# The dilated stage in pairs of a large and a small step, with two homes for the large steps' turned probabilities

### Which function is being tuned?

```python
def banded_window_attn(q, k, v, dilation, n_w, slopes):   # gathered_window_attn: the same for new tokens
    ...
    scores = jnp.where(valid[None, :, None, None], scores + bias[None, None], -jnp.inf)
    m = jnp.max(scores, axis=-1)
    p = jnp.exp(scores - m[..., None])
    s = jnp.sum(p, axis=-1)
    o = jnp.einsum('bnhgqk,bnkhd->bnqhgd', p, vv.astype(jnp.float32))
    ...

def odd_mixer(x, pos, hist, w_in, b_in, w_group, scale, w_out, b_out):
    proj = x @ w_in + b_in
    u, q, k, v = jnp.split(proj, [C_WIDTH, C_WIDTH + D_QKV, C_WIDTH + 2 * D_QKV], axis=-1)
    ...
    if hist is None:
        parts = [banded_window_attn(q, k, v, d, w // d, slopes) for w, d in D_BRANCHES]
    else:
        k_all = jnp.concatenate([k_cache, k], axis=1)
        v_all = jnp.concatenate([v_cache, v], axis=1)
        parts = [gathered_window_attn(q, k_all, v_all, n_hist, d, w // d, slopes) for w, d in D_BRANCHES]
    y_d = combine_branches(parts).reshape(Bn, T, D_QKV)
    ...
    mix = jnp.concatenate([y_c, y_d], axis=-1) @ w_out + b_out
```

### Which lines change?

Steps 2p and 2p + 1 become a pair p. TensorE's loop over pairs has two turns of the large step, the values of the two steps before, all other turns of the pair, and then scores; the scores of the next pair but one lie in two places. In an even pair the turns and values of a sequence and two pieces of scores of the next follow, in an odd one its third piece. PTB is doubled and moves from the raw-weight buffer to two slots of the split weights; the output projection's weights use the two other slots, its first two tiles are split near the stage's end and its next two are loaded before the wait for the last step. Outputs of odd steps use bank 6, which they share with the sequences' scores.

```diff
-PER_SEQ = STEPS_D // DEC_BATCH
+PAIRS = STEPS_D // 2
...
-        PTB = at("PTB", [P, 16, P], F32, o_wr)
+        PTB = at("PTB", [P, 2, 16, P], F32, o_ws + 2 * 8192)
...
+        def slot(t):
+
+            return (t + (2 if t >= T_OOUT else 0)) % NSLOT
...
-            return PTL if m % 2 else PTB
+            return PTL if m % 2 else PTB[:, m // 2 % 2, :, :]
...
-        def new_tokens(m):
-
-            seq = []
-            if m == STEPS_D - 1:
-                seq.append(("turn", DEC_BATCH - 1))
-            elif m % PER_SEQ == 0 and m:
-                if m < STEPS_D:
-                    seq.append(("turn", m // PER_SEQ - 1))
-            elif m > PER_SEQ and m % PER_SEQ in (1, 2) and m < STEPS_D:
-                seq.append((("values", "output")[m % PER_SEQ - 1], m // PER_SEQ - 1))
-            if m == STEPS_D:
-                seq += [("values", DEC_BATCH - 1), ("output", DEC_BATCH - 1)]
-            return seq
+        def turns_first(p):
+
+            b, odd = divmod(p, 2)
+            return [("d", 2 * p, 0), ("d", 2 * p, 1)] + ([("output", b - 1)] if odd and b else [])
+
+        def turns_second(p):
+
+            b, odd = divmod(p, 2)
+            return ([("d", 2 * p, e) for e in range(2, len(parts_d(2 * p)))]
+                    + [("d", 2 * p + 1, e) for e in range(len(parts_d(2 * p + 1)))]
+                    + ([("s", b - 1, e) for e in range(3)] if b and not odd else []))
 
         turn = {}
-        for m in range(STEPS_D + 1):
-            if m < STEPS_D:
-                for e in range(len(parts_d(m))):
-                    turn["d", m, e] = len(turn)
-            for what, b in new_tokens(m):
-                for e in range(3 if what == "turn" else 1):
-                    turn[("s", b, e) if what == "turn" else (what, b)] = len(turn)
+        for p in range(PAIRS):
+            for key in turns_first(p) + turns_second(p) + ([("values", p // 2 - 1)] if p and p % 2 == 0 else []):
+                turn[key] = len(turn)
+        for key in [("s", DEC_BATCH - 1, e) for e in range(3)] + [("values", DEC_BATCH - 1), ("output", DEC_BATCH - 1)]:
+            turn[key] = len(turn)
...
-            sp.wait_ge(od_evac, STEPS_D)
             for t in range(T_OOUT + 2, T_OOUT + 4):
                 weight(t)
+            sp.wait_ge(od_evac, STEPS_D)
...
-                if m >= 2:
-                    act.wait_ge(od_mm, m - 1)
+                if m >= 4 or m == 3:
+                    act.wait_ge(od_mm, m - 1 if m % 2 else m - 3)
...
-            d_exp(0)
-            d_exp(1)
-            act.wait_ge(w_split, T_OOUT + 2)
-            for m in range(STEPS_D):
-                b, phase = divmod(m, PER_SEQ)
-                n = len(parts_d(m))
-                for e in range(min(2, n)):
-                    d_turned(m, e)
-                if m + 2 < STEPS_D:
-                    d_exp(m + 2)
-                if phase == 3:
+            for m in range(3):
+                d_exp(m)
+            for p in range(PAIRS):
+                b, odd = divmod(p, 2)
+                for e in range(2):
+                    d_turned(2 * p, e)
+                if odd and b:
+                    s_output(b - 1)
+                if p + 1 < PAIRS:
+                    d_exp(2 * p + 3)
+                for e in range(2, len(parts_d(2 * p))):
+                    d_turned(2 * p, e)
+                for e in range(len(parts_d(2 * p + 1))):
+                    d_turned(2 * p + 1, e)
+                if b and not odd:
+                    for e in range(3):
+                        s_turned(b - 1, e)
+                if p + 2 < PAIRS:
+                    d_exp(2 * p + 4)
+                if odd:
                     s_exp(b)
-                for e in range(2, n):
-                    d_turned(m, e)
-                if phase == 3 and b + 1 < DEC_BATCH:
-                    q_block_diag(b + 1)
-                new_tokens_step(m)
-            act.wait_ge(pt_mm, turn["s", DEC_BATCH - 1, 2] + 1)
+                    if b + 1 < DEC_BATCH:
+                        q_block_diag(b + 1)
+                elif b:
+                    s_scaled(b - 1)
+            for e in range(3):
+                s_turned(DEC_BATCH - 1, e)
             mix_high(0)
             mix_high(1)
-            new_tokens_step(STEPS_D)
+            s_scaled(DEC_BATCH - 1)
+            s_output(DEC_BATCH - 1)
...
-                    if g == 2 and j < 2:
-                        w_high(T_OOUT + j)
...
-                dve.tensor_copy(Y[:, 4 + c, qb * P:qb * P + P], bank(7, P)).then_inc(od_evac, 1)
+                dve.tensor_copy(Y[:, 4 + c, qb * P:qb * P + P], bank(7 - m % 2, P)).then_inc(od_evac, 1)
...
+            d_norm(1)
+            d_scores(3)
             dve.wait_ge(bs_in, 32)
-            for m in range(STEPS_D):
-                b, phase = divmod(m, PER_SEQ)
-                if m:
-                    d_output(m - 1)
-                if b and phase == 1:
+            for p in range(PAIRS):
+                b, odd = divmod(p, 2)
+                if p + 1 < PAIRS:
+                    d_norm(2 * p + 2)
+                if p:
+                    d_output(2 * p - 2)
+                    d_output(2 * p - 1)
+                if b and not odd:
                     s_weight(b - 1)
-                if m + 1 < STEPS_D:
-                    d_norm(m + 1)
-                if m + 3 < STEPS_D:
-                    d_scores(m + 3)
-                if phase < 3:
-                    s_scores(b, phase)
+                if p + 1 < PAIRS:
+                    d_norm(2 * p + 3)
+                if p + 2 < PAIRS:
+                    d_scores(2 * p + 4)
+                for e in ((2,) if odd else (0, 1)):
+                    s_scores(b, e)
+                if p + 2 < PAIRS:
+                    d_scores(2 * p + 5)
+                if p == PAIRS - 2:
+                    for j in range(2):
+                        w_high(T_OOUT + j)
+            d_output(STEPS_D - 2)
...
-                if m:
-                    pe.wait_ge(od_evac, m)
+                if m >= 2:
+                    pe.wait_ge(od_evac, m - 1)
+                if m % 2:
+                    pe.wait_ge(ss_taken, 3 * (m // 4) + (2 if m % 4 == 1 else 3))
                 for kb in range(nk):
                     for h in range(2):
-                        last = pe.matmul(PS[h * HD:h * HD + HD, 7, 0:P], VD[:, kb, (2 * c + h) * HD:(2 * c + h) * HD + HD],
+                        last = pe.matmul(PS[h * HD:h * HD + HD, 7 - m % 2, 0:P], VD[:, kb, (2 * c + h) * HD:(2 * c + h) * HD + HD],
...
+                if 2 * b + e // 2:
+                    pe.wait_ge(od_evac, 4 * b + 2 * (e // 2))
...
-            for m in range(3):
+            for m in range(4):
                 d_scores(m)
-            for m in range(STEPS_D):
-                b, phase = divmod(m, PER_SEQ)
-                n = len(parts_d(m))
-                for e in range(min(2, n)):
-                    d_turn(m, e)
-                if m:
-                    d_values(m - 1)
-                for e in range(2, n):
-                    d_turn(m, e)
-                new_tokens_step(m)
-                if m + 3 < STEPS_D:
-                    d_scores(m + 3)
-                if phase < 3:
-                    s_scores(b, phase)
+            for p in range(PAIRS):
+                b, odd = divmod(p, 2)
+                for e in range(2):
+                    d_turn(2 * p, e)
+                if odd and b:
+                    s_output(b - 1)
+                if p:
+                    d_values(2 * p - 2)
+                    d_values(2 * p - 1)
+                for e in range(2, len(parts_d(2 * p))):
+                    d_turn(2 * p, e)
+                for e in range(len(parts_d(2 * p + 1))):
+                    d_turn(2 * p + 1, e)
+                if b and not odd:
+                    for e in range(3):
+                        s_turn(b - 1, e)
+                if p + 2 < PAIRS:
+                    d_scores(2 * p + 4)
+                if odd:
+                    s_scores(b, 2)
+                else:
+                    s_scores(b, 0)
+                    if b:
+                        s_values(b - 1)
+                    s_scores(b, 1)
+                if p + 2 < PAIRS:
+                    d_scores(2 * p + 5)
+            d_values(STEPS_D - 2)
             d_values(STEPS_D - 1)
-            new_tokens_step(STEPS_D)
+            for e in range(3):
+                s_turn(DEC_BATCH - 1, e)
+            s_values(DEC_BATCH - 1)
+            s_output(DEC_BATCH - 1)
```

More of the change, by code:

```diff
@@ L487, in _, with rest @@
         def _(pool):
-            def rest(slot, raw, hi):
+            def rest(place, raw, hi):
                 pool.wait_ge(w_hi, hi)
-                pool.tensor_tensor(WS[:, slot, 1, :], WR[:, raw, :], WS[:, slot, 0, :].bitcast(F32),
+                pool.tensor_tensor(WS[:, place, 1, :], WR[:, raw, :], WS[:, place, 0, :].bitcast(F32),
                                    ALU.subtract).then_inc(w_split, 1)
             def one(t):
```

(18 more changed lines are left out.)

### Where does the old version spend its time?

The page is one execution under the profiler, slowest core; times in us unless marked ns, Lnnn a source line. Parts: engine busy times, 40 slices in busy tenths (PEclk is TensorE's granted clock), DMA queues, the critical chain, the costliest instruction groups (busy, mean ns, idle before and its releaser), DMA issues.

```text
span 2534.0 us, 39501 instructions
## 1 busy us (share of the span) xinstructions
PE 2446.9 (97%) x16054; PEld 2339.0 (92%) x16054; DVE 895.0 (35%) x2027; ACT 652.0 (26%) x1358; POOL 505.2 (20%) x254
## 2 busy tenths in 40 slices
PE   8999999999999999999999888899999999999997
PEld 8888998999999999998999555798999999999996
DVE  3555525322222222325224755435322322322324
ACT  1223315121121121124100556524122122022023
POOL 2111215221221221224211000124311311311310
PEclk9999999999999999999999999999999999999998
DMA  5200412232232232232211757442232232232221
GB/s 180 68 17 26 122 34 67 75 125 65 76 124 66 75 124 66 74 124 69 70 34 67 257 217 260 151 45 75 84 105 77 86 101 77 88 99 77 88 83 71
DMA packets 77269, 240.12 MB, mean 95 GB/s; under 512 B 25184, under 2 KB 42208, under 8 KB 69344
## 3 DMA queue, kind: packets, MB, share of 16 engines
q1 hardware_dynamic: 60480, 167.65, 19.6%
q10 hardware_dynamic: 16688, 71.05, 9.7%
HBM read 224.78 MB, written 81.71 MB: 121 GB/s over the span
## 4 chain that ended last, share of the span: by engine, by line
PE 66%; issue 21%; POOL 5%; DVE 4%; ACT 2%; DMA 1%; SPq 0%; POOLq 0%; DVEq 0%; ACTq 0%
PE PS L1299 57%; POOL WS L491 5%; PE PS L1328 1%; PE PS L1344 1%; ACT SMB L729 1%; PE PS L1605 1%; PE PS L1579 1%; PE PS L1644 1%; PE PS L1380 1%; PE PS L1618 1%; PE PS L1593 1%; PE PS L1405 1%; PE PS L1423 0%; DMA WR<-in_w 0%; ACT PTB L738 0%
## 5 line engine op out<-in xcount | busy, mean ns | idle before, releaser
L1299 PE MATMUL PS<-XS,WS 128*128 128x384 f32 (+1 forms) x8208 | 1388.1, 328 | 25.3 <-DVE XS L846 10.9
L1299 PEld LDWEIGHTS PS<-XS,WS 128*128 128x128 f32 x8208 | 1357.5, 189 | 41.1 <-issue 23.0
L491 POOL TENSOR_TENSOR WS<-WR,WS 128x1024 fp32r<-128x1024 f32 x178 | 435.1, 2445 | 1888.7 <-DVE WS L861 1059.7
L1299 PE MATMUL PS<-HID,WS 128*128 128x384 f32 (+1 forms) x4608 | 766.8, 326 | 4.1 <-DVE X L1071 2.6
L1299 PEld LDWEIGHTS PS<-HID,WS 128*128 128x128 f32 x4608 | 758.2, 188 | 6.7 <-DVE X L1071 4.3
L670 ACT ACTIVATE RT<-PS 128x384 f32<-128x384 f32 (+1 forms) x192 | 90.9, 473 | 1102.5 <-PE PS L1299 1102.5
L1052 DVE TENSOR_TENSOR HID<-ST,HID 128x384 fp32r<-128x384 f32 (+1 forms) x192 | 107.9, 562 | 611.5 <-ACT HID L676 611.5
L1071 DVE TENSOR_TENSOR X<-X,PS 128x384 f32<-128x384 f32 (+1 forms) x336 | 178.4, 531 | 399.7 <-PE PS L1299 399.6
L674 ACT ACTIVATE ST<-RT 128x384 f32<-128x384 f32 (+1 forms) x192 | 97.6, 508 | 7.8
L676 ACT ACTIVATE HID<-ST 128x384 fp32r<-128x384 f32 (+1 forms) x192 | 97.7, 509 | 6.0
L504 POOL TENSOR_TENSOR XS<-X,XS 128x384 fp32r<-128x384 f32 (+1 forms) x72 | 70.4, 997 | 60.2 <-DVE XS L869 40.5
(11 more groups left out here) (170 smaller groups left out, 1244.7 us busy)
## 6 DMA issues: line engine op xcount, KB each, us to landing
WR<-in_w SPq DMA_DIRECT2D x178, 512.0 KB, 3.3
out_d_ks<-in_cache_d_k ACTq DMA_DIRECT2D x96, 340.0 KB
out_d_vs<-in_cache_d_v ACTq DMA_DIRECT2D x96, 340.0 KB
KC<-in_kt SPq DMA_DIRECT2D x16, 1024.0 KB, 11.5
VCD<-in_cache_d_v SPq DMA_DIRECT2D x16, 1024.0 KB, 7.1
X<-in_x SPq DMA_DIRECT2D x6, 768.0 KB, 6.4
TH<-in_th SPq DMA_DIRECT2D x4, 1024.0 KB, 10.4
KC<-in_kt SPq DMA_DIRECT2D x8, 512.0 KB, 10.9
```

The source lines that it names most:

```text
L491: pool.tensor_tensor(WS[:, slot, 1, :], WR[:, raw, :], WS[:, slot, 0, :].bitcast(F32), ALU.subtract).then_inc(w_split, 1)
L1299: last = pe.matmul(out[:, 0:gw], WS[:, slot, a, (off + k) * P:(off + k + 1) * P], src[:, b, k, c0:c0 + gw], start=(n == 0), stop=(n == 3 * ...
```

### How fast was the old version?

| | before |
|---|---|
| time, median of 3 runs | 2536.5 us (2535.44 to 2538.86) |
| profiled execution: its time | 2536.05 us |
| profiled execution: its span | 2534.0 us |
| TensorE busy | 2446.9 us, 97% |
| VectorE, ScalarE, GpSimd busy | 895.0, 652.0, 505.2 us |
| TensorE busy of 40 us, from 1480 us | 35.52 us |

### Did it help?

The kernel needs nearly the same time, 0.19% more.

| | before | after |
|---|---|---|
| time, median | 2535.85 us (12 runs) | 2540.24 us (2537.15 to 2548.76, 12 runs) |
| ratio to before | | 1.0019, interval 1.001 to 1.0028 |
| profiled execution: time, span | 2536.05, 2534.0 us | 2543.88, 2541.8 us |
| TensorE busy | 2446.9 us | 2454.3 us |
| granted clock, whole span | 0.989 | 0.986 |

The change makes the kernel 4.4 us slower. The profiled execution after lies 3.6 us above the median of its kernel, so its trace shows more of the loss than a usual run has; over the 12 runs the time goes with the mean granted clock, from 2537.15 us at 0.989 to 2548.76 us at 0.983.

A forecast was written before the change was run, and what follows sets the result against it. The prediction took TensorE as the dilated stage's busiest engine, stopped by waits for ScalarE's copies. It summed 2536.5 + 5 (stage) + 2.5 (start) - 2 (end) = 2542 us, with a range of 2522 to 2551 us.

The forecast's parts named there:

- The stage's middle, forecast +5 us: Dilated stage: TensorE's stops for ScalarE's copies come to 3.4 us a sequence in place of 2.7, about +5 us.
- the turns wait behind the small exponent: Dilated stage, each sequence: TensorE stops again for copies standing behind the small exponent, about 1.2 us.
- the wait for the next pair's first copies: Dilated stage, odd pair: ScalarE works two exponents before the next pair's first copies; TensorE stops about 1 us.
- the third, 1.3 us for runs of turns: Longer runs of turns: two banks and one copying engine make TensorE wait at each, about 1.3 us a sequence.
- 3.4 us a sequence in place of 2.7 us: Dilated stage: TensorE's three stops for copies total 3.4 us for each of eight sequences, before about 2.7 us.
- The start, forecast +2.5 us: Start of the dilated stage: more exponents ahead of the first copy and later values cost about +2.5 us.
- three exponents ahead of the first copy: Stage's start: three exponents instead of two stand ahead of the first copy; part of the +2.5 us.
- values a pair later: Stage's start: values begin a pair later than before; part of the +2.5 us.
- The end, forecast -2 us: Stage's end: the residual's reload no longer stands behind two weight tiles, taking back most of ScalarE's 2.8 us wait: about -2 us.
- The way to the other side: Dilated stage: copies keep up, 17 of 21.5 us go, the end wins 2 us: about 2517 us; faster by over 0.2%: 0.36.
- the same sum: Dilated stage before: TensorE's turns and output turns waiting for copies behind large exponents, 11.2 + 5.7 + 4.6 = 21.5 us.

### Why was the prediction right, and which of its terms were not?

The forecast was slower by 5.5 us, to 2542 us, in a range of 2522 to 2551 us. Measured were 2540.24 us, 4.4 us slower, inside the range and the way that was forecast. The ratio of 1.0019 falls, by a hair, among the outcomes within 0.2%, which were given the smallest chance, 0.24; its interval, 1.001 to 1.0028, reaches to both sides of that bound. That the sum came within 2 us is luck: of 5 us in the stage, 2.5 us at its start and -2 us at its end no term has the right size, and two terms were missing that go against each other.

**Main cause.** At full clock the order by pairs makes the dilated stage 7.1 us longer, 203.83 us against 196.72 us, each kernel filled with extra transposes, which nothing reads, so that its granted clock was 1.00. Most of that lies at the start, where the deeper order has to be filled: from the first scores to the first sequence's values it is 40.15 us against 33.96 us, 6.2 us more. The middle is 0.7 us shorter and the end 1.65 us longer; put on equal work, start, middle and end are 5.7, 1.3 and 0.1 us longer. On top the clock falls more often, six times against once in the two profiled stages: filling the idle spells gave the changed kernel 4.3 us back and the kernel before 2.7 us. Against it stands a gain that nobody was after: the stage begins 3.5 us earlier, because two weight splits no longer run beside VectorE's pooling sums. 7.1 - 3.5 = 3.6 us, and 1.6 us of clock that is the change's own: 5.2 us by this account, where 4.4 us were measured. The ratios, each to the kernel before in its own series, divide it otherwise: 0.9998 - 0.9991 = 0.0007 or 1.8 us between the filled kernels, and 5.3 - 2.3 = 3.0 us of clock. The intervals of the filled kernels overlap, so how the loss divides between order and clock is settled only to some 2 us.

**The stage's middle, forecast +5 us.** The mechanism was there: the large exponent stands right behind its scores (ScalarE idled 40.7 us for minima, before 3.0 us) and the turns wait behind the small exponent, 1.40 us where about 1.2 us were forecast. But the wait for the next pair's first copies, forecast as 1 us, was 0.24 us in one kind of pair and 1.36 us in the other, in turn, and the third, 1.3 us for runs of turns, was several waits of 0.3 to 0.6 us. TensorE's waits in the middle came to 19.4 us, before 19.2 us. The step that failed is 3.4 us a sequence in place of 2.7 us: over the six sequences of this stretch it was 3.2 us in both kernels. At full clock the middle was 145.54 us against 146.27 us; it has one large step's scores less in it (1.99 us, which the pairs do ahead of the first sequence's values), so like for like it is about 1.3 us longer, not 5 us.

**The start, forecast +2.5 us.** It was +6.2 us at full clock, about 5.7 us when the stretch is put on equal work (the pairs have those 1.99 us of scores more in it and 1.53 us of values less). Of the two reasons given, three exponents ahead of the first copy and values a pair later, the first is worth little: with the fourth scores and the third exponent put back behind the first copies the kernel took 2540.92 us, and with the pairs' idle spells filled as well the start took 40.16 us against 40.15 us, though at a granted clock of 0.96, which may hide up to about 1 us. The other stands by the traces: values, which are work to put into TensorE's waits, begin 22.2 us after the first scores, before 12.3 us, and until then TensorE waits for minima, exponents and copies; its waits in the start went from 6.3 to 10.0 us in the two profiled executions, where the lower clock after the change covers part of them. That this delay causes the rest of the 5.7 us is read from the traces, and no run undid it alone.

**The end, forecast -2 us.** Nothing came. ScalarE's idling for the reload did go from 2.8 us to 0. But TensorE's wait in the output projection was 3.8 us before and after: it ended with VectorE's first residual addition, which stood behind VectorE's own splitting of the columns, a group of 7.80 us in both traces. The step that failed: a wait of ScalarE was taken for one that ends last. The trace of before shows what ended last, and beside it GpSimd's subtractions for two weight tiles:

```profile
PE PS L1299 <- DVE X L1036: 3.8, 1, 3.8
1611.88 6.62 POOL L491 TENSOR_TENSOR WS<-WR,WS 128x1024 fp32r<-128x1024 f32 x2 [209.18 <-DVE WS L856]
1612.32 7.80 DVE L846 TENSOR_TENSOR XS<-Y,XS 128x1536 fp32r<-128x1536 f32 x2
```

The next such split, of 1280 columns, took 1.48 us, so two of 1536 would take about 3.6 us by estimate and not 7.80 us. This looks like the standing still beside GpSimd that was found ahead of the stage, and would be worth about as much as TensorE's wait; no run tried it.

**Not in the forecast: the clock.** TensorE's idle spells were counted at their own length, and what follows them at full clock. In the profiled execution after the change TensorE's busy time in the stage rose by 8.1 us for the same instructions, at a granted clock of 0.88 in the start and 0.96 in the middle. Extra transposes in the idle spells, work that nothing reads, held it at 1.00, and the median fell from 2540.24 to 2535.95 us.

**Not in the forecast: the earlier start.** The forecast has no term for the move of two weight splits out of VectorE's pooling sums, where TensorE waited 3.5 us for VectorE. With the splits moved right behind these sums, in the kernel before and alone, that wait was 0.3 us and the time 2531.87 us, ratio 0.9984, interval 0.9975 to 0.9993.

**The way to the other side**, 2517 us if the copies kept up (below the stated range), did not come: the waits of the sequences' turns did vanish, all but 2.4 of 16.9 us, and others of the same sum took their place. Moving the small exponent out of the way of the copies, which should have taken these away too, made it 2546.44 us, since VectorE then idled up to 6.09 us for that exponent with the next minima behind it, and TensorE's scores waited 15.0 us for minima in place of 6.6 us.

### What carries over to other kernels?

Where three engines work a chain in a fixed order, a wait that is reordered away tends to come back in front of another engine's queue: count the waits of all places in the stage before and after, not the one that is removed, and price the filling of a deeper pipeline by itself: here a stage of some 200 us paid about 6 us for it. Look at the granted clock beside the waits, because an idle spell can cost nearly as much again behind it (1.13 us behind 1.40 us here), and spare work in the spell is a cheap way to tell the two apart. And when a change moves work off an engine "for room", look at what ran beside it there: here the side effect (a split no longer beside VectorE's sums, 3.5 us) was a larger gain than anything that came of what the change was made for.

### What did the runs show of the hardware?

VectorE's operations with two inputs in SBUF did not slow down in proportion beside GpSimd's subtraction, they stood still. The subtraction, begun 0.02 us after a VectorE addition, took 3.46 us, where VectorE ran only operations with one input in SBUF about 2.5 us (5.05 us for two); the addition after it took 3.31 us instead of 1.23 us. A multiplication of 16 columns took 2.27 us instead of 0.17 us: it ended 0.03 us behind the subtraction. VectorE's bias-and-minimum beside GpSimd's two subtractions took 0.69 us, and in the kernel before, with no GpSimd operation beside it, 0.69 us too; it reads PSUM and one tile of SBUF. The Trainium skill says in "SBUF — State Buffer", section "SBUF: two separate sides", that the two engines share a pair of ports as an exclusive lock, held for a whole instruction, and that VectorE needs it for an operation with two inputs from SBUF, against a GpSimd operation that reads SBUF. The trace agrees on both: the addition and the multiplication have two inputs in SBUF and stood, the minimum has one and did not.

TensorE's granted clock fell from 1.00 to 0.50 behind idle spells of 1.4 to 2.8 us, in some sequences and not in others with the same wait: right behind 1.40 us at 1442 us, a little later behind others, and not behind 1.40 us at 1492 us. How often it does so differs from run to run: over the 12 runs of the changed kernel the mean granted clock was 0.983 to 0.989, and the time 2548.76 to 2537.15 us.
